# One layer of a hybrid streaming encoder on one core: convolution weights split by column groups, weight sums of the output projection on one engine, another order of seven products

## The chip, the cores and the metric

The kernel runs on 1 core of one Trainium2 chip. The metric is the device time of one execution in microseconds (us), as the median of several runs. The engines are named as in the profile: PE (TensorE, matmuls), DVE (VectorE), ACT (ScalarE), POOL (GpSimd), and SP, whose queue issues most of the loads and stores.

## What is computed

One layer over a prompt of 2048 rows and over a sample batch of 8 streams of 16 rows with 1024 cached positions each; rows are 1024 wide. Cut to what matters:

```python
h = rmsnorm(x, norm_g)
proj = einsum('btd,de->bte', h, w_in)
pu, pg, q, k, v, ag, fl, cb, cc, cx, cgate = split(proj)
pooled = trailing_means(pu, windows=(2, 4, 8, 16)) - pu
a = (einsum('btgc,gcd->btgd', pooled, pool_w) * pool_scale) * silu(pg)      # 256 columns
b = forgetting_attention(rmsnorm(q), rmsnorm(k), v, logsigmoid(fl + b_f)) * silu(ag)   # 512
z = cc * cx
c = (cb * sum(conv_w[j] * shifted(z, j) for j in range(3))) * silu(cgate)   # 256
x_out = x + einsum('bte,ed->btd', concat[a, b, c], w_out)
```

Besides x_out the outputs are the new keys, values, log forget gates and states.

## The kernel before

All is fp32. Every matrix product is made of three matmuls on rounded parts: high·high, high·low and low·high. So each weight and each operand has to be split first: ACT makes the high part (a copy into the rounded type), DVE the low part (the difference). Each engine runs its own list of instructions in the order in which the code writes it, and semaphores tie the lists together; no scheduler moves anything. A bank is one PSUM accumulator of 128x512.

**Input stage (`input_stage`, L93).** The input weight is used in seven phases, GATE, VAL, KEY, QRY, POOL, CONV0 and CONV1, one after the other, in one pair of buffers `w_hi` and `w_lo` (8 rows k of 128 partitions, 512 columns). In the last three phases a unit (`channel_unit`, L949 is its matmul) is one column group g of 128 channels for one chunk of tokens; 8 rows k by 3 matmuls make 24 matmuls of 384 tokens (256 in the last chunk, number NCK, which holds the sample rows). There are 6 chunks, and 4 units to each. A row of the next phase's weight is loaded into one of four raw buffers (L340), its high part is made by ACT with the norm gain as scale (`split_w`, L551) and its low part by DVE (L677). Row k of the new weight may overwrite row k of the old one when the old phase's last unit has used it (`w_used`). The first unit of the new phase waits for each of the eight rows in turn. The last four rows' loads wait until the low parts of the first four have freed the raw buffers. `pool_sums` (L822 to L844) makes trailing sums of a chunk on DVE, `pool_product` (L1031) multiplies them on PE, `pool_mix` (L862) writes the product to the stage's output.

**Sample attention** ends in value products (L2088) for each of 8 streams. `output` on DVE (L1975 to L1991) normalizes them; one of its steps, L1979, works on 128x8 elements.

**Output projection (`output_projection`, L2150).** Its 17 tiles of 128 rows are the 16 of the prompt and the sample tile. Tiles 0 and 1 and the sample tile are multiplied directly (L2585, 48 matmuls). The other 14 tiles go in 7 pairs: a pair's rows and the weight are seen as 2x2 blocks, and seven products (L2612, 12 matmuls each) replace eight, with sums of operand blocks S1 to S4 and of weight blocks T1 to T4. The left operands A11, A12, A21, A22 are 512 pooled/convolved values (`mix`, from `load_mix`) and attention values transposed on PE (`turn`, L2580) after `load_att`; S sums, and low parts (`low`, L2477), are DVE's. The weight blocks' sums are made once: T1 = B12 - B11 and T2 = B22 - T1 on DVE (L2502, L2505), T3 = B22 - B12 and T4 = B21 - T2 on POOL (L2336, L2338), each 128x2048; ACT makes their high parts (`high_t`, L2363), DVE the low parts (`low_t`, L2467). POOL also makes four additions for each pair (L2343 to L2348). Before the pairs DVE splits the eight weight rows (L2462) and adds x to the first two tiles (`add_x`, L2456). Results of a pair are u2, u3, u4 (intermediate sums) and y11, y22, y21, y12 (quarters of the pair's output).

The order of products, splits and outputs stands in tables at the head of the function:

```python
PRODUCTS = ((A11, B11), (S2, T2), (A12, B21), (S3, T3), (S1, T1), (A22, T4), (S4, B22))
SPLIT_ORDER = (A11, A12, S2, S3, S1, A22, S4)
SUM_ORDER = (S3, S2, S4, S1)
OUT_ORDER = ("u2", "y11", "u3", "y22", "u4", "y21", "y12")
```

## Time and profile before

| | us |
|---|---|
| runs | 1565.47, 1571.77, 1574.16 (median 1571.77) |
| the profiled execution | 1569.85 |
| its span in the profile | 1568.1 |
| PE busy | 1514.4 (97%) |
| DVE busy | 892.2 (57%) |
| ACT busy | 654.6 (42%) |
| POOL busy | 455.7 (29%) |

The span runs from the first to the last instruction in the records; 1.75 us of the execution lie outside it. All times below are counted from the span's start. A row of a timeline is the start, the length, the engine, the line in the code, the operation with out<-in, shapes and types, and a count where several stand together; square brackets hold the idle time of the engine just before and what ended it.

### The profile page before, as it was taken

What the parts mean: (1) busy time and instruction counts of PE and PEld (TensorE: products, weight loads), DVE (VectorE), ACT (ScalarE), POOL (GpSimd) and SP (SyncE); (2) the same over time, 40 slices, a digit from 0 to 9 for tenths busy, and PEclk for the clock granted to TensorE, in tenths of its full rate; (3) what the DMA queues carried; (4) which work ended last, traced back from release to release, by engine and by line L of the source; (5) the groups of instructions that cost most, each with busy time, mean ns of one, the idle gap of its engine ahead of it and who ended that gap; (6) DMA issues with size and microseconds to landing.
All of it is one profiled execution on the core that took longest, in us unless ns stands there. A gap on an engine that the chain in (4) does not pass through costs nothing.

```text
span 1568.1 us, 24740 instructions
## 1 busy us (share of the span) xinstructions
PE 1514.4 (97%) x9212; PEld 1339.2 (85%) x9212; DVE 892.2 (57%) x2145; ACT 654.6 (42%) x1379; POOL 455.7 (29%) x736
## 2 busy tenths in 40 slices
PE   8999999999999999999999999999998899998999
PEld 8997878878899899998888888888887787777887
DVE  4333112242444423224888988988987788787663
ACT  5443121121211201114977877877876444432220
POOL 2110005555400000113444444444433345322221
PEclk9999999999999999999999999999999999999999
DMA  4533123122100201312233233232323656633442
GB/s 160 154 108 97 49 83 105 47 74 75 56 33 20 71 19 38 75 30 50 50 70 70 52 68 67 54 68 63 54 86 124 206 197 219 236 119 138 161 155 88
DMA packets 177288, 144.65 MB, mean 92 GB/s; under 512 B 103887, under 2 KB 136560, under 8 KB 177168
## 3 DMA queue, kind: packets, MB, share of 16 engines
q1 hardware_dynamic: 174656, 134.08, 29.2%
q10 hardware_dynamic: 2448, 8.91, 1.4%
q8 instruction: 74, 1.21, 0.3%
q0 software_dynamic: 64, 0.07, 0.1%
q14 instruction: 46, 0.38, 0.1%
HBM read 106.50 MB, written 36.53 MB: 91 GB/s over the span
## 4 chain that ended last, share of the span: by engine, by line
PE 70%; DVE 9%; POOL 7%; issue 6%; ACT 4%; DMA 4%; SPq 0%; POOLq 0%; DVEq 0%; ACTq 0%
PE banks L949 18%; PE banks L943 13%; PE banks L2612 8%; PE banks L1581 6%; PE banks L1572 4%; PE banks L1567 3%; POOL in_h_rstd L521 3%; PE banks L1597 3%; PE banks L1598 3%; POOL in_out L526 2%; PE banks L2058 2%; PE banks L1550 2%; PE banks L2039 2%; ACT pa_s_ring L1421 2%; DVE in_out L779 1%
## 5 line engine op out<-in xcount | busy, mean ns | idle before, releaser
L943 PE MATMUL banks<-in_w_hi,in_xt_hi 128*128 128x512 f32 (+1 forms) x680 | 240.7, 354 | 3.6 <-DVE in_w_lo L677 1.8
L943 PE MATMUL banks<-in_w_hi,in_xt_lo 128*128 128x512 f32 (+1 forms) x680 | 238.1, 350 | 0.0
L943 PE MATMUL banks<-in_w_lo,in_xt_hi 128*128 128x512 f32 (+1 forms) x680 | 237.3, 349 | 0.0
L1471 DVE CUSTOM_DVE_ANT_0 pa_s_ring<-banks,pa_f_b 128x512 f32<-128x512 f32 (+2 forms) x320 | 193.1, 603 | 35.6 <-PE banks L1572 32.3
L1519 DVE TENSOR_TENSOR pa_pt_lo<-banks,pa_pt_hi 128x512 fp32r<-128x512 f32 (+2 forms) x320 | 193.0, 606 | 21.0 <-ACT pa_pt_hi L1450 18.4
L949 PE MATMUL banks<-in_xt_hi,in_w_hi 128*128 128x384 f32 (+1 forms) x576 | 194.2, 337 | 5.6 <-DVE in_w_lo L677 5.4
L949 PE MATMUL banks<-in_xt_hi,in_w_lo 128*128 128x384 f32 (+1 forms) x576 | 190.0, 330 | 0.0
L949 PE MATMUL banks<-in_xt_lo,in_w_hi 128*128 128x384 f32 (+1 forms) x576 | 189.6, 329 | 0.0
L1450 ACT ACTIVATE pa_pt_hi<-banks 128x512 fp32r<-128x512 f32 (+2 forms) x320 | 166.6, 534 | 54.1 <-PE banks L1581 53.1
L1581 PE MATMUL banks<-ident,pa_s_ring 128*128 128x128 f32 x1088 | 174.0, 275 | 9.6 <-DVE pa_pt_lo L1519 4.3
L1597 PE MATMUL banks<-pa_pt_hi,pa_vs 128*128 128x256 f32 x576 | 163.6, 300 | 0.4 <-DVE pa_parts L1499 0.3
L1421 ACT ACTIVATE pa_s_ring<-pa_s_ring,pa_least 128x1024 f32<-128x1024 f32 (+7 forms) x160 | 154.5, 965 | 0.0
L1598 PE MATMUL banks<-pa_pt_lo,pa_vs 128*128 128x256 f32 x576 | 153.1, 282 | 0.0
L943 PEld LDWEIGHTS banks<-in_w_hi,in_xt_hi 128*128 128x128 f32 x680 | 127.8, 188 | 23.9 <-DVE in_w_lo L677 3.8
L943 PEld LDWEIGHTS banks<-in_w_hi,in_xt_lo 128*128 128x128 f32 x680 | 127.8, 188 | 18.5
L943 PEld LDWEIGHTS banks<-in_w_lo,in_xt_hi 128*128 128x128 f32 x680 | 127.9, 188 | 18.2 <-issue 0.2
L1567 PE MATMUL banks<-pa_ks,pa_q_h 128*128 128x512 f32 (+2 forms) x320 | 138.0, 431 | 0.0
L1581 PEld LDWEIGHTS banks<-ident,pa_s_ring 128*128 128x128 f32 x1088 | 122.8, 140 | 16.3 <-ACT pa_s_ring L1421 12.5
L1572 PE MATMUL banks<-pa_ks,pa_q_l 128*128 128x512 f32 (+2 forms) x320 | 127.4, 398 | 0.0
L949 PEld LDWEIGHTS banks<-in_xt_hi,in_w_hi 128*128 128x128 f32 x576 | 108.6, 189 | 11.0 <-DVE in_w_lo L677 9.6
L1597 PEld LDWEIGHTS banks<-pa_pt_hi,pa_vs 128*128 128x128 f32 x576 | 109.1, 189 | 10.2 <-DVE pa_parts L1499 4.8
L1598 PEld LDWEIGHTS banks<-pa_pt_lo,pa_vs 128*128 128x128 f32 x576 | 109.2, 190 | 6.3
(298 smaller groups left out, 2918.4 us busy)
## 6 DMA issues: line engine op xcount, KB each, us to landing
sa_k_c<-in_cache_k_dram SPq DMA_DIRECT2D x8, 2048.0 KB, 9.1
sa_v_c<-in_cache_v_dram SPq DMA_DIRECT2D x8, 2048.0 KB, 8.2
in_w_raw<-in_w_in_dram SPq DMA_DIRECT2D x40, 256.0 KB, 4.0
out_dram<-in_out SPq DMA_DIRECT2D x34, 256.0 KB, 2.0
out_dram<-op_x ACTq DMA_DIRECT2D x17, 512.0 KB, 3.1
op_x<-in_x_prompt_dram SPq DMA_DIRECT2D x16, 512.0 KB, 3.9
in_x<-in_x_prompt_dram SPq DMA_DIRECT2D x14, 512.0 KB, 3.6
pa_f_b<-scratch_f SPq DMA_DIRECT2D x28, 256.0 KB, 5.2
```

The source lines that it names most:

```text
L943: mm = pe.matmul(ps[:, u % NBANK, 0:n], tile_of(xa, t)[:, k, :], wa[:, k, c0:c0 + n], start=(k == 0 and q == 0), stop=(k == KT - 1 and q = ...
L949: mm = pe.matmul(ps[:, u % NBANK, 0:chunk_tokens(c)], wa[:, k, c0:c0 + P], xa[c][:, k, :], start=(k == 0 and q == 0), stop=(k == KT - 1 an ...
L1421: act.activation(sc, sc, ACT.Exp, bias=lowest, scale=-1.0, accum_out=rsum[:, h % 2, j, c:c + 1]).then_inc(exp_done, 1)
L1450: act.activation(pt_hi[g % 2][:, b:b + nb, (j % 2) * P:(j % 2 + 1) * P], ps_t[:, TURN_USE[h, j, n] % 3, 0:nb * P].rearrange("p (b q) -> p ...
L1471: done = dve.tensor_tensor_reduce(scores_of(j)[:, b * P:(b + nb) * P], ps_s[:, (h * NQD + at) % 3, 0:nb * P], f_b[h % 2][:, b * P:(b + nb) ...
L1519: dve.tensor_tensor(pt_lo[g % 2][:, b:b + nb, cols], ps_t[:, TURN_USE[h, j, n] % 3, 0:nb * P].rearrange("p (b q) -> p b q", q=P), pt_hi[g ...
L1567: pe.matmul(out, q_h[:, (4 * h + c) % NQC, j % 4, :], keys, start=True, stop=False)
L1572: pe.matmul(out, q_l[:, (4 * h + c) % NQC, j % 4, :], keys, start=False, stop=True).then_inc(scored, 1)
L1581: mm = pe.transpose(ps_t[:, to, k * P:(k + 1) * P], scores_of(j)[:, (b + k) * P:(b + k + 1) * P], ident[:, :])
L1597: pe.matmul(ps_o[g % 2][:, 0:2 * P], v, pt_hi[g % 2][:, k, :], start=(k == 0), stop=False)
L1598: mm = pe.matmul(ps_o[g % 2][:, 0:2 * P], v, pt_lo[g % 2][:, k, :], start=False, stop=(k == 2 * g + 1))
L2612: mm = pe.matmul(ring(pair, i), ma[:, n, :], wa[:, n, :], start=(n == 0 and q == 0), stop=(n == NM - 1 and q == 2))
```

## The change

**Convolution weights by column groups.** For CONV0 and CONV1 the weight comes in eight slabs s, 0 to 3 for CONV0 and 4 to 7 for CONV1. A slab is one column group of 128 columns with all 8 rows, 512 KB; two raw buffers (`slab_raw`) take turns. SP loads slab s when the low part of slab s-2 is made. POOL multiplies the slab by the norm gain in place, ACT copies the high part, DVE subtracts the low part, and PE waits once for each unit of the first chunk, for that unit's slab. ACT may overwrite a column group as soon as the old phase's last unit of that group is done, so `w_used` falls away in these phases.

```diff
+        def load_slab(s):
+            if s < 2:
+                sp.wait_ge(w_lo_done, KT * POOL + NRAW)
             else:
+                sp.wait_ge(w_lo_done, slab_low(s - 2))
+            at = C0 + (2 * SLAB_GROUP[s % 4] + s // 4) * P
+            sp.dma_start(slab_raw[:, s % 2, :, :], w_v[:, :, at:at + P]).then_inc(slab_loaded(s)[0], 16)
...
-        load_first_rows(CONV0)
-        for n in range(2 * NCK - 1):
+        load_slab(0)
+        load_slab(1)
+        for n in range(2 * NCK):
             store_mix(n)
-        load_other_rows(CONV0)
-        for n in range(2 * NCK - 1, 2 * NCK + 2):
+        load_slab(2)
+        load_slab(3)
+        for n in range(2 * NCK, 2 * NCK + 2):
             store_mix(n)
-        load_first_rows(CONV1)
+        load_slab(4)
+        load_slab(5)
...
-        load_other_rows(CONV1)
+        load_slab(6)
+        load_slab(7)
...
+        for s in range(N_SLAB):
+            pool.wait_ge(*slab_loaded(s))
+            gain = g_in[:, :].rearrange("p (k o) -> p k o", o=1).to_broadcast([P, KT, P])
+            pool.tensor_tensor(slab_raw[:, s % 2, :, :], slab_raw[:, s % 2, :, :], gain, ALU.mult).then_inc(gains, 1)
...
+        def high_slab(s):
+            act.wait_ge(gains, 2 + s + 1)
+            act.wait_ge(proj, unit(POOL + s // 4, NCK, s % 4) + 1)
+            act.activation(slab_of(w_hi, s), slab_raw[:, s % 2, :, :], ACT.Copy).then_inc(w_hi_done, 1)
...
+        def low_slab(s):
+            dve.wait_ge(w_hi_done, slab_low(s))
+            dve.tensor_tensor(slab_of(w_lo, s), slab_raw[:, s % 2, :, :], slab_of(w_hi, s).bitcast(F32),
+                              ALU.subtract).then_inc(w_lo_done, 1)
...
             for k in range(KT):
-                if c == 0 and g == 0:
-                    pe.wait_ge(w_lo_done, KT * ph + k + 1)
+                if c == 0 and g == 0 and ph == POOL:
+                    pe.wait_ge(w_lo_done, KT * POOL + k + 1)
+                elif c == 0 and k == 0 and ph > POOL:
+                    pe.wait_ge(w_lo_done, slab_low(4 * (ph - CONV0) + g))
```

DVE's list at the end of the POOL phase, before, from the mix of the last full chunk's second half (L862; L677 is a row's low part, L822 begins `pool_sums` of the last chunk):

```order
L862 SCALAR_TENSOR_TENSOR in_mix<-banks,in_scale,in_gate_p 128x384 [waits in_act_emptied_bank,in_pooled_multiplied,in_mix_stored1]
L677 SCALAR_TENSOR_TENSOR in_w_lo<-in_w_raw,in_g_in,in_w_hi 128x512 [waits in_w_hi_done] x8
L822 TENSOR_TENSOR in_s_a<-in_u 128x142 [waits in_pooled_ready,in_pooled_multiplied,in_act_emptied_bank]
L823 TENSOR_TENSOR in_s_b<-in_s_a 128x140 [waits in_vector_steps]
L825 TENSOR_TENSOR in_s_a<-in_s_b 128x136 [waits in_vector_steps]
L826 TENSOR_TENSOR in_s_b<-in_s_a 128x128 [waits in_vector_steps]
```

and after, first from the same mix (now L907; L723 is a slab's low part, L867 begins the same `pool_sums`):

```order
L907 SCALAR_TENSOR_TENSOR in_mix<-banks,in_scale,in_gate_p 128x384 [waits in_act_emptied_bank,in_pooled_multiplied,in_mix_stored1]
L723 TENSOR_TENSOR in_w_lo<-in_slab_raw,in_w_hi 128x8x128 [waits in_w_hi_done]
L867 TENSOR_TENSOR in_s_a<-in_u 128x142 [waits in_pooled_ready,in_pooled_multiplied,in_act_emptied_bank]
L868 TENSOR_TENSOR in_s_b<-in_s_a 128x140 [waits in_vector_steps]
L870 TENSOR_TENSOR in_s_a<-in_s_b 128x136 [waits in_vector_steps]
```

and further on, from the end of those sums to the first step of CONV0 (L933):

```order
L888 COPY in_tail_u<-in_u 128x15
L889 COPY in_ends_u<-in_us 128x120
L723 TENSOR_TENSOR in_w_lo<-in_slab_raw,in_w_hi 128x8x128 [waits in_w_hi_done]
L907 SCALAR_TENSOR_TENSOR in_mix<-banks,in_scale,in_gate_p 128x256 [waits in_act_emptied_bank,in_pooled_multiplied,in_mix_stored2]
L723 TENSOR_TENSOR in_w_lo<-in_slab_raw,in_w_hi 128x8x128 [waits in_w_hi_done] x2
L907 SCALAR_TENSOR_TENSOR in_mix<-banks,in_scale,in_gate_p 128x256 [waits in_act_emptied_bank,in_pooled_multiplied,in_mix_stored3]
L933 MEMSET in_z 128x2
```

The eight low parts of rows, which stood together ahead of the sums, became one slab ahead of them, one behind them, and two around the next `pool_mix`. In the same way ACT's eight high parts are spread over the last chunk, and the slabs of CONV1 over CONV0's last chunk (the low part of slab 4 before its z, 5 before its y, 6 and 7 around its mix).

**Weight sums and products of the output projection.** All four T sums are DVE's, in the order T1, T3, T2, and T4 later; POOL's two subtractions and its wait for the sample rows' split are gone. S4·B22, the product without a T, moves from last to fifth; splits and outputs follow (S4 before S1 and A22; y12 before y21; pair 1 keeps the old order of splits). The second transposes of a pair (`turn(1)`) come after product 2 rather than 1. Some buffers change place (`att`, A11's and S4's high parts, `p1`, `u2`).

```diff
-    PRODUCTS = ((A11, B11), (S2, T2), (A12, B21), (S3, T3), (S1, T1), (A22, T4), (S4, B22))
+    PRODUCTS = ((A11, B11), (S2, T2), (A12, B21), (S3, T3), (S4, B22), (S1, T1), (A22, T4))
...
-        pool.tensor_tensor(t_raw[T3], b22, b12, ALU.subtract).then_inc(t34_made, 1)
-        pool.wait_ge(t12_made, 2)
-        pool.tensor_tensor(t_raw[T4], b21, t_raw[T2], ALU.subtract).then_inc(t34_made, 1)
...
+        make_t(T1, b12, b11)
+        make_t(T3, b22, b12)
+        make_t(T2, b22, t_raw[T1])
...
+        add_x(1, 0, 3)
         add_x(1, 1, 4)
-        low_t(T4)
-        low(1, S4)
+        make_t(T4, b21, t_raw[T2])
         for pair in range(1, NPAIR):
...
                 low(pair + 1, A11)
+            if pair == 1:
+                low_t(T4)
...
             product(pair, 1)
+            product(pair, 2)
             if pair < NPAIR - 1:
...
                 turn(1)
-            for i in range(2, 7):
+            for i in range(3, 7):
                 product(pair, i)
```

DVE's list before, from the S1 sum (L2493) to the first split of pair 2; L2467 are the low parts of T3, T1 and T4 in this order, L2477 those of operands, L2456 is `add_x`:

```order
L2493 TENSOR_TENSOR op_a_sum_222<-banks,op_mix 128x512
L2477 TENSOR_TENSOR op_a_lo_217<-op_a_sum_222,op_a_hi_210 128x512 [waits op_hi_done]
L2467 TENSOR_TENSOR op_t_lo<-op_t_202,op_t_hi_199 128x2048 [waits op_w_hi_done]
L2456 TENSOR_TENSOR op_x_228<-banks,op_x_228 128x512 [waits op_product_done]
L2467 TENSOR_TENSOR op_t_lo<-op_t_201,op_t_hi_197 128x2048 [waits op_w_hi_done,op_t1_t2_made]
L2477 TENSOR_TENSOR op_a_lo_216<-banks,op_a_hi_209 128x512 [waits op_hi_done]
L2456 TENSOR_TENSOR op_x_228<-banks,op_x_228 128x512 [waits op_product_done]
L2467 TENSOR_TENSOR op_t_lo<-op_w_raw_188,op_t_hi_200 128x4x512 [waits op_w_hi_done]
L2477 TENSOR_TENSOR op_a_lo_221<-op_a_sum_226,op_a_hi_213 128x512 [waits op_hi_done]
L2477 TENSOR_TENSOR op_a_lo_214<-op_mix,op_a_hi_207 128x512 [waits op_hi_done,op_product_done]
```

and after (L2543 is the S1 sum, L2511 the low parts of T1 and T4, L2527 those of operands, L2500 `add_x`, L2517 the sum T4):

```order
L2543 TENSOR_TENSOR op_a_sum_223<-banks,op_mix 128x512
L2527 TENSOR_TENSOR op_a_lo_218<-op_a_sum_223,op_a_hi_211 128x512 [waits op_hi_done]
L2527 TENSOR_TENSOR op_a_lo_217<-banks,op_a_hi_210 128x512 [waits op_hi_done]
L2511 TENSOR_TENSOR op_t_lo<-op_t_202,op_t_hi_198 128x2048 [waits op_w_hi_done]
L2527 TENSOR_TENSOR op_a_lo_222<-op_a_sum_227,op_a_hi_214 128x512 [waits op_hi_done]
L2500 TENSOR_TENSOR op_x_229<-banks,op_x_229 128x512 [waits op_product_done] x2
L2517 TENSOR_TENSOR op_w_raw_189<-op_w_raw_189 128x4x512 [waits op_t_made]
L2527 TENSOR_TENSOR op_a_lo_215<-op_mix,op_a_hi_208 128x512 [waits op_hi_done,op_product_done]
L2511 TENSOR_TENSOR op_t_lo<-op_w_raw_189,op_t_hi_201 128x4x512 [waits op_w_hi_done]
```

T3's low part now stands ahead of the S1 sum (out of this piece), S4's low part moved ahead of `add_x` of tile 1, and T4's sum and low part stand at the end, with pair 2's first low part between them.

**Loads moved up.** On SP, the attention rows' load (L2275, after L2328) goes ahead of the second half of the output weights (L2291, after L2344), the first `mix` load (L2279, after L2332) between its rows; later the second `mix` load goes ahead of the x rows. Before:

```order
L2291 DMA op_w_raw_188<-in_w_out_dram 128x1024 [waits op_w_loaded0,sa_k_bank_transposed]
L2291 DMA op_w_raw_188<-in_w_out_dram 128x1024 [waits op_w_loaded1]
L2291 DMA op_w_raw_188<-in_w_out_dram 128x1024 [waits op_w_loaded2]
L2291 DMA op_w_raw_188<-in_w_out_dram 128x1024 [waits op_w_loaded3]
L2275 DMA op_att_231<-scratch_att 128x512 [waits pa_stored1,pa_stored0,pa_stored2,in_mix_stored3,pa_stored3,in_mix_stored2,sa_chunk_scored,in_mix_stored1,in_mix_stored0]
L2275 DMA op_att_232<-scratch_att 128x512
L2279 DMA op_mix<-scratch_mix 128x4x256
```

After:

```order
L2328 DMA op_att_232<-scratch_att 128x512 [waits pa_stored2,pa_stored1,pa_stored3,pa_stored0,sa_k_bank_transposed]
L2328 DMA op_att_233<-scratch_att 128x512
L2344 DMA op_w_raw_189<-in_w_out_dram 128x1024 [waits op_w_loaded0]
L2344 DMA op_w_raw_189<-in_w_out_dram 128x1024 [waits op_w_loaded1]
L2332 DMA op_mix<-scratch_mix 128x4x256 [waits in_mix_stored3,in_mix_stored2,sa_chunk_scored,in_mix_stored1,in_mix_stored0]
L2344 DMA op_w_raw_189<-in_w_out_dram 128x1024 [waits op_w_loaded2]
L2344 DMA op_w_raw_189<-in_w_out_dram 128x1024 [waits op_w_loaded3]
```

The attention rows and `mix` stood behind all four weight rows; now the former stand ahead of all of them and the latter behind two.

## Rows read from the trace of the kernel before

**Rows 1.** The page, chain that ended last: shares of the span by engine.

```profile
PE 70%; DVE 9%; POOL 7%; issue 6%; ACT 4%; DMA 4%; SPq 0%; POOLq 0%; DVEq 0%; ACTq 0%
```

**Rows 2.** PE's waits, 410 to 640: us in total, times, longest.

```profile
PE banks L949 <- DVE in_w_lo L677: 5.4, 5, 1.7
```

**Rows 3.** PE's timeline at CONV0 and CONV1: start, us, line, operation, [idle before <-releaser].

```profile
522.03 0.34 PE L949 MATMUL banks<-in_xt_hi,in_w_hi 128*128 128x384 f32 x1
...
525.97 0.44 PE L949 MATMUL banks<-in_xt_hi,in_w_hi 128*128 128x384 f32 x1 [1.67 <-DVE in_w_lo L677]
...
529.98 0.34 PE L949 MATMUL banks<-in_xt_hi,in_w_hi 128*128 128x384 f32 x1
...
622.16 0.34 PE L949 MATMUL banks<-in_xt_hi,in_w_hi 128*128 128x384 f32 x1
...
632.35 0.34 PE L949 MATMUL banks<-in_xt_hi,in_w_hi 128*128 128x384 f32 x1
```

**Rows 4.** Windows: busy us (operations) of each engine, granted PE clock, DMA.

```profile
630.00:633.00 3.00, 3.00 (x13) 3.00 (x12) 0.00 (x0) 0.49 (x1) 0.00 (x0) 0.62 0.13 46
1415.50:1421.00 5.50, 5.43 (x15) 4.43 (x16) 5.50 (x6) 1.11 (x2) 2.18 (x1) 0.52 0.31 107
```

**Rows 5.** Timelines of the load queue, ScalarE and VectorE at CONV0.

```profile
521.33 2.35 SPq L340 DMA_DIRECT2D in_w_raw<-in_w_in_dram  x4
...
519.18 0.28 ACT L623 ACTIVATE in_us<-banks 128x128 f32<-128x128 f32 x1
...
529.21 0.30 DVE L822 TENSOR_TENSOR in_s_a<-in_u 128x142 f32<-128x142 f32 x1
...
533.71 0.22 DVE L844 COPY in_ends_u<-in_us 128x120 f32<-128x120 f32 x1
```

**Rows 6.** Timelines at the start of the output projection: PE, load queue, VectorE.

```profile
1369.41 1.83 PE L2580 MATMUL banks<-ident,op_att 128*128 128x128 f32 x8 [2.79 <-DMA op_att<-scratch_att]
...
1371.11 0.78 PE L2088 MATMUL banks<-sa_v_hi,sa_p_hi 128*128 128x512 f32 x1
...
1363.54 0.80 SPq L2275 DMA_DIRECT2D op_att<-scratch_att  x2
...
1369.63 0.69 DVE L1982 TENSOR_TENSOR sa_o_own<-banks,sa_own_inv 128x512 f32<-128x512 f32 x1
```

**Rows 7.** PE's timeline in pair 1 and at pair 2's transposes.

```profile
1402.44 0.39 PE L2612 MATMUL banks<-op_w_hi,op_a_hi 128*128 128x512 f32 x1
...
1407.37 0.50 PE L2612 MATMUL banks<-op_t_hi,op_a_hi 128*128 128x512 f32 x1 [1.59 <-DVE op_a_lo L2477]
...
1415.57 1.12 PE L2580 MATMUL banks<-ident,op_att 128*128 128x128 f32 x4 [5.14 <-DVE op_a_lo L2477]
...
1435.02 0.60 PE L2580 MATMUL banks<-ident,op_att 128*128 128x128 f32 x4
```

**Rows 8.** POOL's timeline: the fourth addition of two successive pairs.

```profile
1450.51 1.29 POOL L2348 TENSOR_TENSOR op_x<-op_x,op_u 128x512 f32<-128x512 f32 x1 [2.43 <-DVE op_u L2559]
...
1470.70 1.29 POOL L2348 TENSOR_TENSOR op_x<-op_x,op_u 128x512 f32<-128x512 f32 x1 [2.44 <-DVE op_u L2559]
```

**Rows 9.** ScalarE, VectorE on 128x1024; POOL min/median/max ns; page: KB, us to landing.

```profile
1361.39 3.90 ACT L2354 ACTIVATE op_w_hi<-op_w_raw 128x1024 fp32r<-128x1024 f32 x4
...
1373.52 9.16 DVE L2462 TENSOR_TENSOR op_w_lo<-op_w_raw,op_w_hi 128x1024 fp32r<-128x1024 f32 x8
...
L1347 POOL TENSOR_TENSOR pa_vs<-pa_v_raw,pa_vs x8: 2382/2386/2390, 718.5 to 1138.5; 128x1024 fp32r<-128x1024 f32 x8
...
op_x<-in_x_prompt_dram SPq DMA_DIRECT2D x16, 512.0 KB, 3.9
```

**Rows 10.** The eight-element step, min/median/max ns, and POOL's T3.

```profile
L1979 DVE TENSOR_SCALAR sa_own_inv<-sa_own,sa_rsum x8: 230/231/4510, 1248.6 to 1383.0; 128x8 f32<-128x8 f32 x8
...
1382.85 4.61 POOL L2336 TENSOR_TENSOR op_t<-op_w_raw,op_w_raw 128x2048 f32<-128x2048 f32 x1 [17.20 <-DVE op_w_lo L2462]
```

**Rows 11.** VectorE's timeline: the weight sum T1.

```profile
1390.75 2.28 DVE L2502 TENSOR_TENSOR op_t<-op_w_raw 128x2048 f32<-128x2048 f32 x1
```

More of the change, by code:

```diff
@@ L291, in raw_user_before, with slab_of, slab_loaded, slab_low @@
         return max(k for k in range(n) if k % NRAW == n % NRAW and not (k % KT >= NRAW and k // KT in WIDE))
+    SLAB_PLACE = (0, 2, 1, 3)
+    SLAB_GROUP = (1, 2, 0, 3)
+    N_SLAB = 8
+    def slab_of(buf, s):
+        at = SLAB_PLACE[s % 4] * P
+        return buf[:, :, at:at + P]
+    def slab_loaded(s):
+        rows = sum(raw_sem(k) is w_loaded[s % 2] for k in range(KT * CONV0))
+        return w_loaded[s % 2], 16 * (rows + s // 2 + 1)
+    def slab_low(s):
+        return KT * CONV0 + s + 1
     def w_cols(ph):
@@ L632, in on_act @@
                 channels(c, unit(POOL, c, 2 * j), u[:, j, HIST:HIST + n], us[:, j, :, HIST:HIST + NQ], ACT.Copy)
-                if c == NCK and j == 1:
-                    for k in range(KT):
-                        split_w(KT * CONV0 + k)
+                if c == NCK:
+                    high_slab(2 * j)
                 if c:
@@ L655, in on_act @@
                 channels(c, unit(ph, c, 3), gate_c[:, 0:n], cut(gate_c, True, P, 0, NQ), ACT.Silu)
+                if c == NCK and j == 0:
+                    high_slab(7)
                 if j:
@@ L876, in on_dve @@
             if c == NCK:
-                for k in range(KT):
-                    split_w(KT * CONV0 + k)
+                low_slab(0)
             pool_sums(c, 1)
+            if c == NCK:
+                low_slab(1)
             pool_mix(c, 0)
+        low_slab(2)
+        low_slab(3)
         pool_mix(NCK, 1)
@@ L888, in on_dve @@
                 dve.wait_ge(act_took, EMPTIED[unit(ph, c, 0)])
+                if c == NCK and j == 0:
+                    low_slab(4)
                 v = unit(ph, c, 1)
@@ L910, in on_dve @@
                                     zs[:, j, :, NQ:NQ + 2]).then_inc(ends, 1)
+                if c == NCK and j == 0:
+                    low_slab(5)
                 v = unit(ph, c, 2)
@@ L2284, in load_x, with load_w @@
             sp.dma_start(x[t % 4][:, :], rows).then_inc(x_in[t // 2 % 2], 16)
-        def load_w(half):
-            for n in range(HALF):
+        def load_w(half, part):
+            for n in part:
                 if half:
@@ L2428, in on_act @@
                 high(pair + 1, S3)
+                act.wait_ge(proj, proj_count(pair, S4))
+                high(pair + 1, S4)
                 act.wait_ge(proj, proj_count(pair, S1))
                 high(pair + 1, S1)
+            act.wait_ge(out_done, out_count(pair, "y12"))
+            store(2 * pair)
+            if not last:
                 act.wait_ge(proj, proj_count(pair, A22))
@@ L2434, in on_act @@
             store(2 * pair + 1)
-            if not last:
-                act.wait_ge(proj, proj_count(pair, S4))
-                high(pair + 1, S4)
-            act.wait_ge(out_done, out_count(pair, "y12"))
-            store(2 * pair)
         act.wait_ge(out_done, LAST_OUT + 2)
```

131 lines of the change are left out of this document (63 added, 68 removed).

## The prediction

> **What bounds the kernel now.** The chain of work that ended last comes first: 70% of it is TensorE (PE) [rows 1], so only what shortens or fills PE's own gaps moves the end; VectorE (DVE), ScalarE (ACT), GpSimd (POOL) and the load queue (SP) count where PE waits for them. Next is PE's timeline at the places that the diff touches. There are four gaps.
>
> At the start of CONV0 the first matmul of the new weights begins at 522.03, then PE stands for DVE's low weight parts, five times in the pooling and convolution phases together and up to 1.7 us [rows 2]; the second unit starts at 529.98 [rows 3]. A unit is 24 matmuls 0.17 to 0.18 us apart, 4.2 us; it took 7.95, so 3.76 are lost. At CONV1, 30 matmuls run from 622.16 to 632.35 [rows 3]: 10.19 for 5.25, 4.94 lost, of which some 2.4 are idle and the rest matmuls at a mean granted clock of 0.62 behind the gaps [rows 4]. The cause is the order of rows: PE's first unit wants all eight rows of the weight, the last four are asked for only at 521.33, when raw buffers come free [rows 5], and the first of them is low at 525.97 [rows 3].
>
> In the output projection PE waits 2.79 us for attention rows before its transposes at 1369.41, and the last batch's value products begin at 1371.11 [rows 6]. In pair 1 of the seven-product stage it waits 1.59 us, then 5.14 us [rows 7], and continues at a mean granted clock of 0.52 [rows 4]. Later pairs repeat every 20.19 us (two equal POOL additions, 1450.51 and 1470.70) [rows 8]; a product is then about 2.8. Pair 1 starts at 1402.44, pair 2's transposes at 1435.02, one product into that pair [rows 7]: pair 1 takes 1432.2 - 1402.4 = 29.8 us, 9.6 over its period.
>
> **Column groups at CONV0.** The change loads a slab of 512 KB (8 rows by 128 columns), multiplies it by the gain on POOL, splits it on ACT and DVE, and lets PE start a unit when its own slab is low. A step costs 3.9 us for a 512 KB load, 2.39 on POOL (128x1024, two inputs), 3.90/4 = 0.98 on ACT and 9.16/8 = 1.15 on DVE [rows 9]: 8.4 in a row. Slabs 0 and 1 are loaded and multiplied some 80 us early, while POOL has nothing else. Their two multiplications can hold up DVE's pooling sums near that phase's start, by at most 4.8 us; in these phases PE's channel units wait for nothing but low weight parts [rows 2], so the sums run ahead of PE: I take 0, with 0.5 as the bad end. DVE then takes slab 0's low part before pool_sums(NCK,1), in time in which it idles now, by about 518.2; slab 2's load goes out then and lands at about 522.3 (4.2 with the issue). pool_sums begins once ACT has copied its part of the last chunk (519.18 and 0.28) and lasts 4.7 us (529.21 to 533.93 now) [rows 5]: 519.5 to 524.2. So POOL's multiplication of slab 2, 522.3 to 524.7, falls into it.
>
> Whether that matters is read where POOL and DVE overlapped: an eight-element DVE step takes 0.231 us at the median, 4.510 once, and that once began 0.13 us after a POOL subtraction of 4.61 us [rows 10]. DVE stood until POOL was done. I therefore let pool_sums stand for one POOL operation (2.4): it ends at 526.6, slab 1 is low at 527.8, and PE, due at 522.03 + 4.2 = 526.2, waits 1.6. Bounds: no wait (slab 1 low at 525.4), and 2.9 us if slab 3 (asked for at 527.8, low at 536.5, its unit due at 527.8 + 8.4 = 536.2 and the few transposes between) comes 1.3 late as well. I take 1.6: the gain is 3.76 - 1.6 = **2.1** (0.9 to 3.8).
>
> By the Trainium skill, SBUF — State Buffer, section "SBUF: two separate sides", the port pair that GpSimd and VectorE share is locked by whichever instruction starts first, for its whole length. The 4.510 us row agrees for POOL first; by the same rule DVE's own operations would hold POOL off, so slab 2 could come later and pool_sums stay whole, which would make the gain the full 3.8; no row here shows POOL held.
>
> **Column groups at CONV1.** Slabs 4 and 5 can be loaded and multiplied as soon as 2 and 3 are low, some 80 us before. Slab 6's load waits for slab 4's low part, which goes before the last chunk's z, around 616; with 8.4 us it is low at about 625 against 622.16 + 8.4 = 630.5. Slab 7, a unit later, has as much room. **4.9**, with the clock kept; bad end 4.0.
>
> **Start of the output projection.** The load of attention rows moves ahead of the second half of the output weights: now it is asked for at 1363.54, and PE has to wait 2.79 [rows 6]. Four loads less ahead of it cover that. What is late next is DVE's step that frees the value products' bank, 1369.63 to 1370.32 [rows 6]: values start at 1370.35, 0.76 earlier; with a little of the slow matmuls behind the gap **1.0** (0.3 to 2.2).
>
> **Weight sums on DVE.** Removed: POOL's T3 and T4. Added on DVE: two subtractions 128x2048, each like T1, 2.28 [rows 11], 4.6 in all. Given back: the 4.3 that T3 held up the eight-element step [rows 10]. T1, which starts at 1390.75 now, then starts at 1386.5. T1, T3, T2 end at 1388.8, 1391.1, 1393.4. The pooled/convolved rows of pair 1 (mix) are now asked for before T1, not after T2: 3.9 us, they land inside the three sums. Then with 128x512 steps at 0.62 to 0.69 (as the 0.69 step of [rows 6]) and 128x2048 steps at 2.28: low A11, A12 by 1394.7; x rows asked for after T3, there by 1395.3; first tile's additions 1396.5; three S sums 1398.4; low T2 1400.7; low S2, S3 1401.9; low T3 1404.2; S1 sum and low 1405.6; low A22 1406.2; low T1 1409 to 1410 (ACT's high part, twice 0.98, is in front); low S4 1410.4; two additions 1411.6; T4 1413.9; its high part on ACT 1415.9; low T4 1418.1, or 1419.4 if POOL's first addition of the pair (1.29, [rows 8]) shuts DVE out.
>
> PE: pair 1 starts at 1402.44 - 1.0 - 0.4 (a short wait for the second tile's low part goes too; I leave the 0.4 out of the sum). From 1401.0 the products fall due: S2·T2 1403.8, A12 1407, second transposes (need low A22) 1409.4, S3·T3 1410.2, S4·B22 1413.0, S1·T1 1415.8, A22·T4 1418.6. Only the last meets its operand late, by 0 to 0.8. Moving S4·B22 ahead of the two products with late T's is what makes this so: it needs no T. Loss left: 0.4 there, 0.5 in pair 2, since DVE has eight 128x512 steps from low T4 to pair 2's low S2 (1423.1 to 1424.4, due 1424.4). Gain in pair 1: 9.6 - 0.9 = **8.7** (7.0 to 9.8). The slow matmuls go with the 5.14 us gap.
>
> In later pairs the new order makes the store of y12 and low A22 follow POOL's fourth addition. S1·T1 ends 17.5 us into a pair, POOL's addition follows by 20.3, low A22 at 22.5, needed by the next second transposes at 20.2 + 8.7 = 28.9: covered by 6.4 us; **0**.
>
> **The rivals.** *All overlaps miss* (POOL never meets pool_sums, T4 in time): 3.8 + 4.9 + 1.8 + 9.6 = 20.1, 1549.7. For: DVE's steps are short, POOL may slip between; against: the 4.510 row. *The slabs' serial step eats the convolution's gain:* if a load takes twice its 3.9 next to stores, slab 3 is 4 us late at CONV0; gain 0 there, 3 to 4 at CONV1, total about 13, 1556.9. For: a 256 KB row asked for at 521.33 reached PE at 525.97 [rows 3, 5]; against: four loads went out together there, and now one. *DVE becomes the bound in pair 1:* 4.6 us of T sums and collisions put low T4 4 us later; PE waits and runs slow behind it (as after the 5.14 us): gain 17 - 6 = 11, 1559. *Slower:* a wait at the second transposes of every later pair, because low A22 hangs on POOL's addition through y12; it decides from 6.4 us of lateness, and at the price of pair 1 (1.59 idle, then matmuls at half clock, about 4 us a pair) six pairs cost 24 us: 1577. For: two engines and three queues stand in that chain; against: POOL's additions take 1.29 and stand 2.4 us after DVE's [rows 8]. *It doesn't do what it says:* both streams show the moves, so only a load that is no earlier in fact is meant, within 0.5%.
>
> **How the numbers follow.** 2.1 + 4.9 + 1.0 + 8.7 = 16.7. The profiled run took 1569.85 (span 1568.1 and 1.75 around it), 1.9 below the median of 1571.77: 1569.85 - 16.7 = 1553.1. The terms' ends give 12.2 to 20.1 (1549.8 to 1557.7); runs of before spread from 1565.5 to 1574.2, so I reach 1546 to 1561. Chances: forecast 0.56, all overlaps miss 0.14, serial slabs 0.12, DVE bound 0.07, slower 0.04, nothing or half of it within 0.5% 0.07. 0.5%, 7.9 us, is about what a measurement can tell from no change. Faster 0.89, same 0.07, slower 0.04.
>
> **What would show it.** In the profile after: PE's second unit at CONV0 with one wait of 1 to 2 us on DVE (right) or none; CONV1 without a wait and the clock at 1.0; PE's wait for attention rows gone; the eight-element step at 0.23 in all eight; pair 1 about 20.6 us, low T4 near 1418 on the old scale. Wrong: a wait that repeats every 20 us, or a CONV wait longer than 2.5 us.

## The result and the profile after

The changed kernel takes 1555.96 us (median of 1554.16 to 1556.87) beside 1569.32 for the kernel before on the same chip: a ratio of 0.9913 with a 95% interval of 0.9893 to 0.9933. Run once more, unaltered, it takes 1553.40 (1552.25 to 1553.96) beside 1570.31: 0.9893 (0.9873 to 0.9913). The forecast was 1553.1, a gain of 16.7; the gains are 13.4 and 16.9.

PE's timeline of all three profiles (us) can be cut at the same instructions. This table is worked out from such starts; each column adds up to the span. Where two gains stand, the first is the changed kernel's, the second its repeat's.

| stretch | before | changed | again | gain forecast | gain measured |
|---|---|---|---|---|---|
| up to the pooling phase | 417.08 | 417.99 | 417.62 | 0 | -0.9, -0.5 |
| pooling phase | 104.95 | 104.97 | 104.96 | 0 | 0.0 |
| CONV0 | 100.13 | 97.29 | 97.31 | 2.1 | 2.8 |
| CONV1 | 103.92 | 98.99 | 99.00 | 4.9 | 4.9 |
| prompt and sample attention, up to the last stream's score transposes | 639.45 | 639.63 | 638.06 | 0 | -0.2, 1.4 |
| from there to the first direct tile | 13.09 | 15.87 | 13.56 | 1.0 | -2.8, -0.5 |
| direct tiles and product 0 of pair 1, to its first transposes | 26.56 | 25.92 | 25.92 | 0 (0.4 left out) | 0.6 |
| from there to pair 2's first transposes | 29.84 | 20.24 | 20.24 | 9.2 | 9.6 |
| from there to the last matmul of the last product | 117.82 | 117.96 | 119.01 | -0.5 | -0.1, -1.2 |
| from there to the end (the sample tile) | 15.26 | 16.24 | 16.32 | 0 | -1.0, -1.1 |

In stretches that the change doesn't touch, executions differ by 1 to 2 us; such sums are not explained below. Three rows ask for an answer: CONV0, the start of the output projection, and the end.

PE's waits of the changed kernel in the pooling and convolution phases (us in total, times, longest; L723 is a slab's low part, L717 a row's), to be held against [rows 2]:

```profile
PE banks L1002 <- DVE in_w_lo L723: 0.7, 1, 0.7
PE banks L1002 <- DVE in_w_lo L717: 0.5, 1, 0.5
```

The second line belongs to the pooling phase's own start, so one wait of 0.7 is left of four at CONV0 and CONV1. Timelines of PE, POOL and DVE at CONV0, to be held against [rows 3] and [rows 5]:

```profile
522.96 0.34 PE L1002 MATMUL banks<-in_xt_hi,in_w_hi 128*128 128x384 f32 x1
...
528.00 0.41 PE L1002 MATMUL banks<-in_xt_hi,in_w_hi 128*128 128x384 f32 x1 [0.67 <-DVE in_w_lo L723]
...
523.06 2.04 POOL L558 TENSOR_TENSOR in_slab_raw<-in_slab_raw,in_g_in 128x1024 f32<-128x1024 f32 x1 [85.93 <-DMA in_slab_raw<-in_w_in_dram]
...
523.38 1.94 DVE L870 TENSOR_TENSOR in_s_a<-in_s_b 128x192 f32<-128x192 f32 x1
...
526.64 1.22 DVE L723 TENSOR_TENSOR in_w_lo<-in_slab_raw,in_w_hi 128x1024 fp32r<-128x1024 f32 x1
```

POOL's multiplication of slab 2 runs from 523.06 to 525.10; the DVE step of `pool_sums` that begins at 523.38, 0.36 us for this shape before the change, takes 1.94, to 525.32; slab 1's low part ends at 527.86 and PE begins the unit at 528.00. Over the whole of CONV1's start the granted clock (last column but two) stays at 1.00, where [rows 4] had 0.62; the other window, behind PE's gap at the start of the output projection, has 0.50:

```profile
619.00:631.00 12.00, 12.00 (x74) 12.00 (x74) 6.63 (x9) 2.83 (x5) 3.55 (x2) 1.00 0.19 55
...
1365.30:1371.00 5.70, 5.69 (x13) 4.46 (x14) 5.42 (x8) 4.63 (x6) 0.00 (x0) 0.50 0.03 6
```

There, in the changed kernel (POOL's first step on the last stream's values; PE's attention transposes, L2630, the last stream's small score transpose and its values, L2141; the first direct tile, L2635):

```profile
1353.00 3.66 POOL L1921 TENSOR_SCALAR sa_v_hi<-sa_v_c 128x4096 fp32r<-128x4096 f32 x1 [15.06 <-DMA sa_v_n<-out_dram]
...
1359.80 0.38 PE L2630 MATMUL banks<-ident,op_att 128*128 128x128 f32 x2
...
1363.46 0.28 PE L2128 MATMUL banks<-ident,sa_p 128*16 128x128 f32 x1 [2.63 <-DVE sa_p_lo L2018]
...
1365.31 0.79 PE L2141 MATMUL banks<-sa_v_hi,sa_p_hi 128*128 128x512 f32 x1 [1.57 <-DVE sa_o_own L2035]
...
1374.74 0.50 PE L2635 MATMUL banks<-op_w_hi,op_mt_hi 128*128 128x512 f32 x1
```

The 2.79 us wait of [rows 6] is gone; two waits on the values' path, 2.63 and 1.57, stand in its place. In pair 1 (PE's transposes; DVE's low parts of A22, S4 and T4; the eight-element step, min/median/max ns):

```profile
1400.66 0.60 PE L2630 MATMUL banks<-ident,op_att 128*128 128x128 f32 x4
...
1406.63 0.60 PE L2630 MATMUL banks<-ident,op_att 128*128 128x128 f32 x4
...
1400.24 0.68 DVE L2527 TENSOR_TENSOR op_a_lo<-banks,op_a_hi 128x512 fp32r<-128x512 f32 x1
...
1404.12 1.78 DVE L2527 TENSOR_TENSOR op_a_lo<-op_a_sum,op_a_hi 128x512 fp32r<-128x512 f32 x1
...
1411.29 2.29 DVE L2511 TENSOR_TENSOR op_t_lo<-op_w_raw,op_t_hi 128x2048 fp32r<-128x2048 f32 x1 [1.38 <-ACT op_t_hi L2406]
...
L2032 DVE TENSOR_SCALAR sa_own_inv<-sa_own,sa_rsum x8: 230/231/233, 1242.4 to 1377.7; 128x8 f32<-128x8 f32 x8
```

Both waits of [rows 7] are gone, A22's low part is ready at 1400.9 for transposes at 1406.63, and the eight-element step, held up once for 4.510 us in [rows 10], takes 0.23 in all eight. S4's low part, 0.68 at best, takes 1.78: POOL's first addition of the pair shuts it out, which costs PE nothing.

### The profile page after: what moved, and what is told of

It is laid out like the page before. It is cut to its first block, busy times and chain, and to the rows that moved or that the text cites. A ratio compares the mean times of both kernels' runs of the same rounds, so it can differ in the third digit from the quotient of the medians.

```text
span 1555.1 us, 24722 instructions
## 1 busy us (share of the span) xinstructions
PE 1511.0 (97%) x9212; PEld 1338.6 (86%) x9212; DVE 894.9 (58%) x2139; ACT 652.2 (42%) x1371; POOL 462.4 (30%) x742
## 4 chain that ended last, share of the span: by engine, by line
PE 72%; DVE 8%; POOL 8%; issue 5%; ACT 4%; DMA 2%; SPq 0%; POOLq 0%; DVEq 0%; ACTq 0%
PE banks L1002 18%; PE banks L996 13%; PE banks L2662 9%; PE banks L1634 6%; PE banks L1625 4%; PE banks L1620 4%; PE banks L1650 4%; PE banks L1651 3%; POOL in_h_rstd L549 3%; POOL in_out L554 3%; DVE sa_v_lo L2008 2%; PE banks L2635 2%; PE banks L1603 2%; PE banks L2111 2%; PE banks L2092 2%
```

## The experiments

All times stand beside the kernel before on the same chip (1570.3 to 1571.5). Theory A, formed after the result: the attention rows, now asked for between the two halves of the output weights, are in flight with the last stream's values and delay them. For in the changed kernel the load of these values is issued at 1342.51 and POOL's step starts 10.49 us later, released by the small load (32 KB) behind the large one (2 MB); in the kernel before it was 8.75. Rival B: PE, coming earlier, merely meets a path that was hidden. The issue in the changed kernel, then issue and step in the kernel before:

```profile
1342.51 0.40 SPq L1819 DMA_DIRECT2D sa_v_c<-in_cache_v_dram  x1
...
1349.30 0.40 SPq L1766 DMA_DIRECT2D sa_v_c<-in_cache_v_dram  x1
...
1358.05 3.65 POOL L1868 TENSOR_SCALAR sa_v_hi<-sa_v_c 128x4096 fp32r<-128x4096 f32 x1 [13.32 <-DMA sa_v_n<-out_dram]
```

**The convolution part alone.** `input_stage` of the changed kernel, the rest as before.

> The column groups of the convolution weights alone; sample attention and output projection as in the kernel before. If the two parts add up, CONV0 and CONV1 give back 7.7 us of PE time, as in the changed kernel (PE 0.93 us later than before at the start of the pooling phase, 6.8 earlier at the end of CONV1), so about 1562 beside 1569.5. The question for the start of the output projection: the last stream's values and the attention rows are loaded as in the kernel before, but PE arrives some 6 to 7 us earlier. Theory A (the loads moved up delay the last stream's values): POOL's first step on the last values starts 8.7 us after their load is issued, as before, and PE's wait ahead of the last value products is one wait of about 2.8 us on attention rows. Rival B (PE's earlier arrival alone exposes the values' path): POOL's step starts 10.5 us after the issue, and PE waits some 4.2 us.

1560.99, ratio 0.9951 (0.9934 to 0.9969). CONV0 and CONV1 give 7.7 us, as in the changed kernel. PE's waits from 1340 on:

```profile
PE banks L2633 <- DVE op_a_lo L2530: 5.1, 1, 5.1
PE banks L2633 <- DMA op_att<-scratch_att: 3.1, 1, 3.1
PE banks L2665 <- DVE op_a_lo L2530: 1.6, 1, 1.6
```

The three waits of the output projection, 2.79, 1.59 and 5.14 before, are all there, near the old size, so the two parts of the change act apart from each other. POOL's step starts 8.99 us after the issue, as A would have it, though PE came 10 us earlier.

**The first loads in the old order; the attention rows behind two weight rows.** Two kernels.

```diff
-            prompt.stores_landed(sp)
-            load_att(0)
-            load_w(1, (0, 1))
+            load_w(1, range(HALF))
             first.mix_landed(sp)
+            prompt.stores_landed(sp)
             sample.scores_done(sp)
+            load_att(0)
             load_mix(0)
-            load_w(1, (2, 3))
```

> The changed kernel, with the first attention rows and the first mix rows asked for behind all of the second half of the output weights again, as in the kernel before. Theory A: POOL's step on the last values starts 8.7 us after the issue instead of 10.5; PE waits about 2.8 us for attention rows and the first direct tile starts about 2.8 us earlier than in the changed kernel, counted from the eight transposes of the last stream's own scores: total about 1553 beside 1556. Rival B: 10.5 us as in the changed kernel, no gain, 1556 to 1557.

1553.76, ratio 0.9894 (0.9868 to 0.9919). POOL's step 9.11 us after the issue; one wait of PE for attention rows, 3.3 us; 14.24 us to the first direct tile, against 15.87.

```diff
-            prompt.stores_landed(sp)
-            load_att(0)
             load_w(1, (0, 1))
+            prompt.stores_landed(sp)
+            load_att(0)
             first.mix_landed(sp)
```

> The changed kernel, with the first attention rows asked for behind two rows of the second half of the output weights instead of ahead of them. Theory A (attention rows in flight with the last values): POOL's step starts 8.7 us after the issue of the values; attention rows land late by under 2 us; the first direct tile starts 1 to 2 us earlier than in the changed kernel. Rival B: POOL's step stays at 10.5 us and PE waits for attention rows and for the values both, as long as in the changed kernel or longer.

1553.43 in a single run. POOL's step 9.12 us after the issue; PE's gap falls into three waits (0.7, 0.5, 1.6), the clock stays at 1.00, 11.87 us to the first direct tile. But part of that is given back. PE now comes earlier to pair 1, where T4's low part is done at 1410.53, and PE stands for the last product:

```profile
1410.63 0.47 PE L2662 MATMUL banks<-op_t_hi,op_a_hi 128*128 128x512 f32 x1 [0.81 <-issue]
```

Pair 1 takes 21.34 us here, 1.1 more than in the changed kernel.

**The small load of values first.** In `load_v` the two loads change places.

> The changed kernel, with the 32 KB load of each stream's new values issued ahead of its 2 MB load of cached values instead of behind it. In the changed kernel POOL's step on the last values waits for the small load, which lands 2 us after the large one. If that order is the cause of the long path, POOL's step starts about 8.2 to 8.7 us after the issue, the two PE waits at the start of the output projection (2.63 and 1.57) shrink by about 1.8 us together, matmuls at the low clock behind them become fewer, and the total falls by 2 to 3 us to about 1553. Rival (the traffic itself delays whatever is asked for last, in any order): the large load lands later instead, POOL's step stays at 10.5 us, no gain.

1552.18, ratio 0.9887 (0.9860 to 0.9913). POOL's step 9.23 us after the large load's issue, two waits of 1.8 and 1.6, 13.85 us to the first direct tile. Up to here all four kernels speak for A or for the order of the loads, the last three with 1.6 to 4.0 us less in that stretch than the profile on record.

**The changed kernel again.** Nothing is edited.

> The changed kernel once more, unaltered, beside the next three on the same chip. Theory A (the attention rows, asked for between the first and second half of the output weights, delay the last stream's values): POOL's step on these values starts 10.2 to 10.8 us after their load is issued again, PE stands in two waits of together about 4 us, and the stretch from the last stream's eight score transposes to the first direct tile takes 15 to 16 us; the time is 1555 to 1557. Rival (the 10.5 us were chance): the step starts about 9.1 us after the issue as in the four other kernels, the stretch takes 13 to 14, and the time is 1553 to 1554.

1553.40, and theory A falls. The same rows as above, of this profile, with DVE's low parts of the last values:

```profile
1349.94 3.65 POOL L1921 TENSOR_SCALAR sa_v_hi<-sa_v_c 128x4096 fp32r<-128x4096 f32 x1 [13.80 <-DMA sa_v_n<-out_dram]
...
1353.63 6.14 DVE L2008 TENSOR_TENSOR sa_v_lo<-sa_v_c,sa_v_hi 128x1024 fp32r<-128x1024 f32 x4 [2.43 <-POOL sa_v_hi L1921]
...
1360.42 0.28 PE L2128 MATMUL banks<-ident,sa_p 128*16 128x128 f32 x1 [1.50 <-DVE sa_p_lo L2018]
...
1362.27 0.51 PE L2141 MATMUL banks<-sa_v_hi,sa_p_hi 128*128 128x512 f32 x1 [1.57 <-DVE sa_o_own L2035]
...
1370.51 0.50 PE L2635 MATMUL banks<-op_w_hi,op_mt_hi 128*128 128x512 f32 x1
```

The load is issued at 1340.70, POOL's step starts 9.24 us later, the waits are 1.50 and 1.57, and it is 13.56 us to the first direct tile. In twelve of thirteen profiles, whatever the order of the loads, POOL's step starts 8.55 to 9.31 us after the issue of the large load; 10.49 is the one on record. What delayed the small load there is not settled; the order alone does not do it. What stays is that no run shows a gain from the move. With it, and the loads of values as they were, six profiles have 12.03, 13.19, 13.35, 13.56, 13.62 and 15.87 us in that stretch; the three without it have 13.09, 13.33 and 14.24; and the whole time is 1553.40 with it and 1553.76 without.

**The sums T3 and T4 on POOL.** As before the change, with their waits; orders and loads stay changed.

```diff
+        pool.tensor_tensor(t_raw[T3], b22, b12, ALU.subtract).then_inc(t34_made, 1)
+        pool.wait_ge(t_made, 2)
+        pool.tensor_tensor(t_raw[T4], b21, t_raw[T2], ALU.subtract).then_inc(t34_made, 1)
...
-        make_t(T3, b22, b12)
...
-        make_t(T4, b21, t_raw[T2])
```

> The changed kernel with the weight sums T3 and T4 back on POOL, all orders and loads else as changed. Theory (the earlier mix rows and the new orders carry pair 1, the engine of the sums adds little): the eight-element DVE step takes 4.5 us again and DVE comes to the first split of pair 1 some 2 to 3.5 us later, but each product still meets its operands, and pair 1 takes 20.2 to 21 us; total within 1 us of the changed kernel. Rival (the sums on POOL were what held pair 1 up): DVE is late enough for PE to wait 2 us or more in pair 1, with matmuls at a low granted clock behind it; pair 1 takes 23 us or more, total 1559 or more.

1554.25 in a single run. Pair 1 takes 22.39 us, between the two expectations. DVE's eight-element step, the first S sum, POOL's T4, and PE's only wait in the pair:

```profile
1374.54 4.49 DVE L2032 TENSOR_SCALAR sa_own_inv<-sa_own,sa_rsum 128x8 f32<-128x8 f32 x1
...
1389.49 3.02 DVE L2539 TENSOR_TENSOR op_a_sum<-op_mix 128x512 f32<-128x512 f32 x1
...
1386.93 5.02 POOL L2393 TENSOR_TENSOR op_w_raw<-op_w_raw 128x2048 f32<-128x2048 f32 x1 [7.93 <-DVE op_w_raw L2525]
...
1407.96 0.47 PE L2668 MATMUL banks<-op_w_hi,op_a_hi 128*128 128x512 f32 x1 [1.93 <-DVE op_x L2508]
```

Both POOL sums shut DVE out (4.49 for 0.23, 3.02 for 0.68). DVE is late with the addition of tile 1, whose bank S4·B22 needs: 1.93 us. Pair 2 then has no wait. The sums on DVE are worth 2.2 us in pair 1 and 0.4 ahead of it (direct tiles 26.33 for 25.92), less the 1.0 that pair 2 loses in the changed kernel's repeat.

**The mix rows of pair 1 late again.** `load_mix(1)` behind T3 and the first x rows.

> The changed kernel with pair 1's mix rows asked for behind the first x rows again, after T1 and T3 are made. They then land about 1390.5 instead of 1384.4 on the scale of the changed kernel, and DVE, which needs them at 1388.0, stands some 2.5 to 3 us, as it stood 3.33 us in the kernel before. If the earlier mix rows carry pair 1: the steps behind move by 3 us, the low part of T4 by as much, to 1416.5, and the last product of pair 1, due about 1415.2, waits 1 to 2 us: pair 1 takes 21.5 to 23. If DVE has slack enough: no PE wait in pair 1, 20.2 us, total as the changed kernel.

1552.11 in a single run, of an execution that was 4 us faster up to the output projection. DVE's first split of pair 1, and PE's waits for tile 1's bank and for T4's low part:

```profile
1383.71 0.69 DVE L2527 TENSOR_TENSOR op_a_lo<-op_mix,op_a_hi 128x512 fp32r<-128x512 f32 x1 [3.28 <-ACT op_a_hi L2425]
...
1402.25 0.47 PE L2662 MATMUL banks<-op_w_hi,op_a_hi 128*128 128x512 f32 x1 [1.18 <-DVE op_x L2500]
...
1409.28 0.47 PE L2662 MATMUL banks<-op_t_hi,op_a_hi 128*128 128x512 f32 x1 [1.25 <-issue]
```

DVE stands 3.28 us; PE waits 1.18 and 1.25, and pair 1 takes 23.14: the early load is worth 2.9. The last row names no releaser, but T4's low part ends at 1409.18, just ahead of it. The first wait I had not foreseen, and 23.14 lies a little beyond the 23 that I gave.

**The second transposes and A22's low part in the old order.**

```diff
             product(pair, 1)
-            product(pair, 2)
             if pair < NPAIR - 1:
...
-        low(1, A22)
+        add_x(1, 0, 3)
         low_t(T1)
-        low(1, S4)
-        add_x(1, 0, 3)
+        low(1, A22)
         add_x(1, 1, 4)
+        low(1, S4)
```

> The changed kernel with the second transposes of a pair directly behind product 1 again, and in pair 1 A22's low part behind T1's, tile 1's first addition ahead of both, as in the kernel before; the products' order and the rest stay changed. On the scale of the changed kernel the transposes then fall due 1404.0 and A22's low part is ready about 1405.6. Theory (each of the three moves carries only its own few microseconds): PE waits 1 to 2 us there, and pair 1 takes 21.2 to 22.5 us instead of 20.2. Rival (this order is what took the 5.14 us wait of the kernel before away): the wait is 4 us or more and matmuls behind it run at a low granted clock; pair 1 takes 25 us or more.

1558.34 in a single run; pair 1 takes 25.70 us, 5.5 more than in the changed kernel: the rival comes nearer, with a wait just under its 4 us. DVE's A22, PE's second transposes, and the windows around them:

```profile
1403.18 0.68 DVE L2527 TENSOR_TENSOR op_a_lo<-banks,op_a_hi 128x512 fp32r<-128x512 f32 x1
...
1403.92 0.69 PE L2630 MATMUL banks<-ident,op_att 128*128 128x128 f32 x2 [3.81 <-DVE op_a_lo L2527]
```

```profile
1400.00:1404.00 4.00, 0.20 (x2) 0.08 (x2) 3.03 (x3) 2.55 (x4) 1.60 (x1) 0.96 0.31 107
...
1404.00:1408.00 4.00, 4.00 (x14) 3.34 (x15) 3.87 (x4) 0.70 (x1) 0.40 (x1) 0.62 0.02 4
```

The wait is 3.81, not 1 to 2, because I had counted from the profile on record, in which PE came late: there DVE's low part of T3 starts 4.6 us ahead of the pair's first transposes, here 1.6 (1395.10 to 1396.74). The rest of the 5.5 is matmuls at a mean granted clock of 0.62 behind the wait. In the repeat of the changed kernel that distance is 3.2 us, so by an estimate from these rows the same order would have cost a wait of 2.2 there: the 5.5 belongs to an execution in which PE came early.

And this profile shows why it came early. At the start of the output projection, which this edit leaves alone, PE has the same two waits as the repeat, yet the clock holds at 1.00 behind them, where the repeat has 0.79, and it is 12.03 us to the first direct tile for 13.56 (PE's two waits, then the window behind them):

```profile
1362.30 0.28 PE L2128 MATMUL banks<-ident,sa_p 128*16 128x128 f32 x1 [1.56 <-DVE sa_p_lo L2018]
...
1364.15 0.50 PE L2141 MATMUL banks<-sa_v_hi,sa_p_hi 128*128 128x512 f32 x1 [1.57 <-DVE sa_o_own L2035]
...
1364.15:1370.81 6.66, 6.66 (x27) 4.92 (x27) 6.37 (x9) 4.91 (x6) 0.00 (x0) 1.00 0.03 7
```

**Slab 1 ahead of the sums.** The two edits of the loads above together with this one:

```diff
                 low_slab(0)
+                low_slab(1)
             pool_sums(c, 1)
-            if c == NCK:
-                low_slab(1)
```

> The changed kernel with three edits together: the first attention rows asked for behind two rows of the second half of the output weights; each stream's 32 KB of new values ahead of its 2 MB of cached ones; the low part of slab 1 ahead of the last pooling sums instead of behind them (DVE stood 1.33 us there, and slab 1 was split in high part before that). The last edit should take away the 0.67 us wait at CONV0's second unit, since POOL's multiplication of slab 2 then only delays the pooling sums, which PE wants a unit later. Together: 4 us at the start of the output projection and 0.7 at CONV0, about 1551 beside 1556. Rival: the gains at the start of the output projection are lost again in the first pair, where DVE then becomes late by as much: 1553.

1553.22, ratio 0.9892 (0.9876 to 0.9909): no gain in the whole, since the start of the output projection had none to give (14.07 us). But CONV0 takes 96.38 for 97.31, and its wait is gone.

**Fifteen idle instructions on DVE.** In the changed kernel the span ends 5.1 us after the last direct matmul's start, before 4.1. In the last 5.2 us of the changed kernel the DMA rows are (queue, packets, MB, share; load or store, KB, us to landing):

```profile
q14 instruction: 1, 0.01, 0.4%
out_dram<-op_x ACTq DMA_DIRECT2D x1, 512.0 KB, 3.6
```

The kernel before has no load of instructions (queue q14) there. Small memsets early in the input stage, on rows that are written again later, shift DVE's list by 15:

```diff
+        for t in range(1, PT):
+            dve.memset(carry[:, t, :], 0.0)
         dve.memset(carry[:, 0, :], 0.0).then_inc(chain, 1)
```

> The changed kernel with 15 more small DVE memsets early in the input stage (rows of a buffer that are overwritten later), where DVE is idle; their own cost on the chain of PE is 0. In the eight profiles in which a load of instructions (8 KB, one DMA engine) falls into the last 4 us, the last store of 512 KB lands 3.6 us after its issue; in the three without it, 2.6. Theory: it is DVE's list that is loaded there; 15 instructions more put the load some microseconds earlier, ahead of the store, the store lands in 2.6, and from the last direct matmul to the end of the span it is 4.1 us instead of 5.1; total 1 us less, about 1552.5. Rival: the load belongs to another engine or is no cause; 3.6 and 5.1 as in the changed kernel.

(Seven profiles had shown it by then, not eight.) 1554.23 (1552.01 to 1554.64), ratio 0.9897 (0.9874 to 0.9920); in its profile the row of the instruction load is gone from the last 5.2 us, and

```profile
out_dram<-op_x ACTq DMA_DIRECT2D x1, 512.0 KB, 2.6
```

the store lands in 2.6, and the end comes 4.18 us after the last direct matmul. The time as a whole can't show 1 us; the stretch does.

**Three edits for the fastest.** The small load first, slab 1 ahead of the sums, the memsets.

> Three edits on the changed kernel, in the hope of the fastest: each stream's 32 KB of new values ahead of its 2 MB of cached ones, slab 1's low part ahead of the last pooling sums, and the 15 memsets. If the gains of the single edits hold (0.9 us at CONV0, 1.0 in the tail if the instruction load moves, and nothing sure from the order of the values): 1551 to 1552, beside 1553.4 to 1556.0 for the changed kernel; the ratio to the kernel before 0.988. If the instruction load doesn't move: 1552.5.

1551.02 (1550.65 to 1551.63), ratio 0.9876 (0.9857 to 0.9895): the lowest median of all, though its interval overlaps the others. CONV0 takes 96.38 us and the end 4.20. DVE's low parts of slabs 0 and 1, and two steps of `pool_sums`:

```profile
517.40 1.22 DVE L723 TENSOR_TENSOR in_w_lo<-in_slab_raw,in_w_hi 128x1024 fp32r<-128x1024 f32 x1
...
522.90 1.96 DVE L872 TENSOR_TENSOR in_s_a<-in_s_b 128x192 f32<-128x192 f32 x1
...
525.22 1.87 DVE L882 SCALAR_TENSOR_TENSOR in_pooled<-in_s_a,in_inv_w,in_us 64x128 f32<-64x128 f32 x1
```

Now two of POOL's multiplications fall into `pool_sums` (1.96 and 1.87 for 0.36 and 0.34), and no one waits for it: PE wants the sums a unit later.

## Why the prediction was right, and where not

**CONV1 and pair 1** went by the steps named. 4.93 measured for 4.9; in pair 1 no operand came late, not even T4's low part, due 1415.4 on the new scale and done at 1413.6. The margin is small where PE comes early: 0.4 us in the repeat (1411.16 and 1410.75), and with the attention rows behind two weight rows PE waits 0.81 us for it, the 0.8 that I gave as the worst. The 0.5 given to pair 2 is there when PE comes early to it (0.8 in the second profile, on its second transposes instead of product 1) and absent when it comes late. Why it went was only argued from orders; the undoings put numbers to it: the order of A22, T1 and the second transposes 5.5, the early mix rows 2.9, the sums off POOL 2.2. They overlap and don't add to 9.6, and the 5.5 was taken where PE came early. The place of S4·B22, which I called what makes it so, was not undone by itself. From the repeat's rows an estimate can be given: without the move A22·T4 would fall due one product sooner, at 1408.41, 2.3 us ahead of T4's low part.

**CONV0:** the mechanism was right, the size too large. I let `pool_sums` stand for a whole POOL operation of 2.39; the multiplication takes 2.04 here, DVE was in its own step for part of it, and lost 1.58. So the gain was 2.8 for 2.1. By the rule that I cited from the Trainium skill, SBUF — State Buffer, section "SBUF: two separate sides", the first to start holds the port pair for its whole length; the trace agrees for POOL first: DVE's step ends 0.22 us after POOL's. For DVE first my rows showed nothing, but the trace of the kernel before does, at the last values: POOL's small step takes 1.65 us when DVE's low parts begin 0.05 us ahead of it, and 0.61 one stream earlier:

```profile
1342.76 0.61 POOL L1871 TENSOR_SCALAR sa_v_hi<-sa_v_n 16x512 fp32r<-16x512 f32 x1
...
1361.74 6.13 DVE L1955 TENSOR_TENSOR sa_v_lo<-sa_v_c,sa_v_hi 128x1024 fp32r<-128x1024 f32 x4 [1.97 <-POOL sa_v_hi L1868]
...
1361.79 1.65 POOL L1871 TENSOR_SCALAR sa_v_hi<-sa_v_n 16x512 fp32r<-16x512 f32 x1
```

At CONV0 POOL got in between two of DVE's short steps, so the result that I gave beside the rule, sums kept whole, did not come about.

**The start of the output projection** is the step that failed. "What is late next is DVE's step that frees the value products' bank ... values start at 1370.35": I took the time of that step as fixed and asked only whether the attention rows come before it. But the step stands in DVE's list behind the low parts of the last values, and these behind POOL and a 2 MB load, and that path moves from run to run by as much as the move could gain. With the attention rows out of the way PE waits 1.50 and 1.57 us for that path instead of 2.79. In the repeat the values start 0.26 us sooner after the score transposes (5.32 for 5.58) and not 0.76, since POOL's step comes 0.49 later after its load's issue (9.24 for 8.75). The rest of the 1.0 was to come from fewer slow matmuls; instead the values take 0.7 us longer to the first direct tile (8.24 for 7.51), at a mean clock of 0.79 for 0.87. Forecast 1.0, measured -0.5. Where the clock holds, as in the run with the second transposes in the old order, the stretch takes 12.03, which is 1.1 less than before: the term's sign hangs on the clock behind the gap, which I had counted only as a small gain. The profile on record loses 2.3 more: 1.1 by the later values, 1.2 by the clock behind the longer gap.

**The end** was not in the sum: -1.0, from an instruction load that the list's new length put beside the last store.

The rivals: no wait repeats every 20 us; DVE did not become the bound in pair 1; the slabs' serial step held. The range rested on CONV0's and pair 1's bounds and on the spread of the runs (the four upper ends add up to 20.7, not 20.1); the failed step and the end together, 2.6 to 4.8 us, lay inside it. That the repeat's 16.9 comes within 0.2 of the forecast is luck: its rows miss by +0.7, +0.6 and +0.4 one way and by -1.5, -0.7 and -1.1 the other, and 0.9 comes from stretches that the change doesn't touch.

## What to carry to other kernels

A wait that ends on one path hides every other path that ends within its length: before a load is moved up, follow every other operand of the next instructions back to its own load. The load that is moved can gain no more than the shortest lead of those over it. When a resource is late at the start of a stage, the order of the steps on the engine that prepares it (here which low part goes first, and behind which product the transposes stand) can be worth more than moving work between engines. And a repeat of the unaltered kernel comes before the experiments that explain its last two microseconds: four kernels seemed to prove a cause that the unedited one then refuted.
